# A two-layer decoder trunk on one core: other order of work where the last input projection hands over to the output projection

## The chip, the cores and the metric

One core of a Trainium2 chip. The engines are TensorE (PE, matmuls, with weight loads shown as PEld), VectorE (DVE), ScalarE (ACT), GpSimd (POOL) and SyncE (SP); data come and go over 16 DMA engines, which SP, ACT and POOL feed. The metric is the device time of one execution in microseconds, as the median of several runs. The kernel before takes 2347.03 us (three runs, 2346.84 to 2348.25).

## What is computed

Two layers on 512 tokens of width 2048, in float32. Layer A is a gated MLP with a causal mixer over chunks of 128 tokens. Layer B, in which the change lies, is attention with forget gates and 16 heads of width 128. Cut to layer B (`j` is the cumulated log forget gate):

```
h = rms_norm(x) * g
q, k, v, z, f = split(h @ w_in)              # w_in: 2048 x (4*2048 + 16)
q, k = rms_norm(q), rms_norm(k)              # per head
cum  = cumsum(log_sigmoid(f + f_bias))       # over tokens
p    = softmax(q @ k.T / sqrt(128) + cum_q - cum_k, causal)   # per head
y    = (p @ v) * silu(z)
x    = x + y @ w_out                         # w_out: 2048 x 2048
```

## The kernel before, in words

Every large product is made in three matmuls, high times high, high times low and low times high, since each float32 operand is split into a high part (ACT, a copy into the matmul's format) and a low part (DVE, the difference). The input projection multiplies 2x2 blocks with seven half-size products, so its weights go through sums (DVE) before they are split. It is cut into units; each unit has two phases of 8 steps, and a step (`first_half`, `second_half`) is 24 or 18 matmuls of 128x512. For each step SP loads the weights into a ring (`load_step`, lines 469 and 471; in the second phase a part is a stored sum, `t_rows`), DVE adds (`sums`), ACT makes the high part (`high`, line 737), DVE the low part (`low`, line 1686), PE multiplies (lines 1224 to 1226) and counts the step in the semaphore `step_done`.

The last unit (`u == NUT - 1`) is followed by the output projection of layer B. That one runs over 8 pairs of heads (`p`), four column blocks (`f`) and two halves of the tokens (`th`): `half_block(p, f, th)` is 12 matmuls, six for each head of the pair (lines 1610 to 1612), into the PSUM pairs `pP` (th 0) and `pX` (th 1). SP loads its weights in tiles of 128x512 (`load2`, line 499) into a ring of four; ACT and DVE split them (`split2`, lines 1168 and 2147); DVE adds each half block to the residual rows in `accb` (`add_half`, line 2159), which are loaded once (line 550, 1 MB each, four of them).

Between the half blocks PE works on the heads of the next pair. One head goes through these stages, each of which waits for the one before:

- PE `score` (three rows of blocks) and `score_last` (the fourth, into a bank that must first be read): line 1477
- DVE `row_logits` and `last_row_logits` (adds the forget row `cum_row`, takes the row minimum): lines 2046, 2054
- ACT `exps` and `last_exp`: lines 1093, 1100
- PE `turn_probs` and `turn_last` (transposes, lines 1510, 1519), copied out by ACT `probs_turned`, `last_turned` (lines 1107, 1113)
- PE `attend` (line 1533), DVE `row_scales` and `gate_head` (line 2074), PE `turn_yb` (line 1541)
- ACT `y_high_b` (line 1121) and DVE `y_low_b` (line 2081), the operands of the half blocks

Heads 0 and 1 have no half blocks to lie between. Head 0 runs, one stage behind a step, in the last phase of the last unit; head 1 and the first stage of head 2 come after the last step. Also there DVE ends the last unit (`sums_end`: `cA`, `e`, `eU`, which read PSUM and set `c21_ready` and `c12_ready`) after ACT has copied `pP` out (`end_leave`).

Each engine executes its list in the order in which it is written by hand, and waits on semaphores. POOL issues the loads of what the heads read: `load_qkT(h)` (512 KB, line 680), `load_vz(p)` (two of 512 KB for a pair, line 685) and `load_cum(h)` (256 KB, line 676). All loads for heads 0 to 3 are issued when the first phase of the last unit is over:

```
            pool.wait_ge(step_done, step_of(NUT - 1, 1, 0))
            load_qkT(0)
            load_vz(0)
            load_qkT(1)
            load_qkT(2)
            load_qkT(3)
            load_vz(1)
```

`step_of(NUT - 1, 1, k)` as a bound of `step_done` means that step k - 1 of the last phase is done.

Of the kernel before, what the change touches and what calls it, by code (L numbers as in the profile page):

```python
# [35 lines left out]
def build_trunk(nc, x, a_norm_g, a_w_in, a_v_norm_g, a_w_s, a_b_s, a_w_out,  # L36
# [17 lines left out]
    R = 4  # L54
# [43 lines left out]
    with ExitStack() as ctx:  # L98
# [261 lines left out]
        def step_of(u, ph, k):  # L360
            return (u * 2 + ph) * KP + k
# [65 lines left out]
        def _(sp):  # L427
# [113 lines left out]
            for u in range(UB, NUT):  # L541
                for ph in range(2):
                    for k in range(KP):
                        if step_of(u, ph, k) >= STEPS + 3:
                            load_step(u, ph, k)
                        if u == NUT - 1 and ph == 1 and k >= 6:
                            for e in range(2):
                                f = 2 * (k - 6) + e
                                sp.wait_ge(step_done, step_of(u, 1, 3 * (k - 6) + 3))
                                sp.dma_start(accb[f][:, :, :], x2_dram[f, :, :, :]).then_inc(accb_loaded[f], 16)  # L550
            sp.wait_ge(lo1_ready, STEPS + NB_U * 2 * KP - 2)
            for i in range(2 * NF * NP):
                load2(i)
            for f in range(NF):
                for th in range(2):
                    sp.wait_ge(half_added, (NP - 1) * 2 * NF + 2 * f + th + 1)
                    sp.dma_start(out_t[:, 2 * th:2 * th + 2, f * FB:(f + 1) * FB],
                                 accb[f][:, 2 * th:2 * th + 2, :]).then_inc(out_stored, 16)
# [4 lines left out]
        def _(pool):  # L563
# [129 lines left out]
            load_cum(1)  # L693
            pool.wait_ge(step_done, step_of(NUT - 1, 1, 0))
            load_qkT(0)
            load_vz(0)
            load_qkT(1)
            load_qkT(2)
            load_qkT(3)
            load_vz(1)  # L700
            for h in range(H):
                if h == 3:
# [13 lines left out]
        def _(act):  # L716
# [406 lines left out]
            for u in range(UB + 1, NUT):  # L1123
                b = u - UB
                turns = KIND[b] == "vz" and KIND[b - 1] == "qk"
                for ph in range(2):
                    for k in range(KP):
                        if ph == 0 and k > 0:
                            store_t2(u, k - 1)
                        elif ph == 1 and k == 0:  # L1130
                            store_t2(u, KP - 1)
                        high(u, ph, k)
                        if ph == 0:
                            if k == 0:
                                end_leave(u - 1)
                                if u - 1 > UB and KIND[b - 2] == "qk" and KIND[b - 1] == "vz":
                                    qk_turned(turns_before(u) - 1)
                            elif KIND[b - 1] == "vz":
                                if k <= 2:
                                    v_scale_b(u - 1, k - 1)  # L1140
                                elif k <= 4:
                                    z_tanh(u - 1, k - 3)
                                elif k == 7 and b == 2:
                                    wf_high()
                            elif k <= 4:
                                qk_square(turns_before(u) // 4, u - 1, QK_ORDER[k - 1])
                            if b == 3 and k == 0:
                                forget_log()
                        else:
                            if k == 0:  # L1150
                                middle_leave(u)
                            if turns and 5 <= k:
                                qk_turned(turns_before(u) + k - 5)
                            if u == NUT - 1:
                                if k == 3:
                                    exps(0)
                                elif k == 4:
                                    last_exp(0)
                                elif k == 5:
                                    probs_turned(0)  # L1160
                                elif k == 6:
                                    last_turned(0)

            def split2(i):
                act.wait_ge(w_loaded[i % R], (B0 + i) // R * 16 + 16)
# [7 lines left out]
                act.activation(qkT_of(h)[:, 0, :], pX[:, 0, :], ACT.Copy)  # L1173
                act.activation(qkT_of(h)[:, 1, :], pX[:, 1, :], ACT.Copy, scale=gk_col).then_inc(qkT_out, 1)

            y_high_b(0)
            end_leave(NUT - 1)
            exps(1)
            last_exp(1)
            split2(0)  # L1180
            split2(1)
            probs_turned(1)
            last_turned(1)
            split2(2)
            exps(2)
            y_high_b(1)
            split2(3)
            for p in range(1, NP + 1):
                e, o, m = 2 * p, 2 * p + 1, 2 * NF * (p - 1)
                for i in range(2 * NF):  # L1190
# [28 lines left out]
        def _(pe):  # L1219
# [330 lines left out]
            for u in range(UB + 1, NUT):  # L1550
                b = u - UB
                for k in range(KP):
                    first_half(u, k)
                for k in range(KP):
                    second_half(u, k)
                    if KIND[b] == "vz" and KIND[b - 1] == "qk" and 3 <= k < 7:
                        h = turns_before(u) + k - 3
                        if k == 3:
                            pe.wait_ge(c11_ready, u + 1)
                            pe.wait_ge(qk_normed, h + 4)  # L1560
                        else:
                            pe.wait_ge(qkT_out, h)
                        turn_head(h, u - 1, pR)
                    elif b == 2:
                        if k == 2:
                            forget_rstd(u)
                        elif 3 <= k < 6:
                            forget((range(0, 3), range(3, 6), range(6, KP))[k - 3])
                    elif u == NUT - 1:
                        if k == 1:  # L1570
                            score(0)
                        elif k == 2:
                            score_last(0)
                        elif k == 3:
                            turn_probs(0)
                        elif k == 4:
                            turn_last(0)
                        elif k == 5:
                            attend(0)
            turn_yb(0)  # L1580
            score(1)
            score_last(1)
            turn_probs(1)
            score(2)
            turn_last(1)
            attend(1)
            turn_yb(1)


            def half_block(p, f, th):  # L1590

                m = (p * NF + f) * 2 + th
                if m == 0:
# [5 lines left out]
                if f == 0 and th == 1 and 2 <= p < 6:  # L1599
                    pe.wait_ge(qkT_out, H - HG + p - 1)  # L1600
                dst = (pP, pX)[th]
                for k in range(2):
                    n = (p * NF + f) * 2 + k
                    pe.wait_ge(lo_ready, B0 + n + 1)
                    pe.wait_ge(yl_ready, 2 * p + k + 1)
                    y = y_of(2 * p + k)
                    for t in range(2):
                        c = (2 * th + t) * P
                        a, b = y[:, 0, c:c + P], y[:, 1, c:c + P]
                        pe.matmul(dst[:, t, :], a, w2_hi[:, n % R, :], start=(k == 0), stop=False)  # L1610
                        pe.matmul(dst[:, t, :], a, w2_lo[:, n % R, :], start=False, stop=False)  # L1611
                        mm = pe.matmul(dst[:, t, :], b, w2_hi[:, n % R, :], start=False, stop=(k == 1))  # L1612
                    if th == 1:
                        mm.then_inc(tile2_used, 1)
                if th == 0:
                    mm.then_inc(half_done, 1)

            for p in range(1, NP + 1):
                e, o = 2 * p, 2 * p + 1
                if 1 < p < NP:  # L1620
                    score(e)
                if 3 <= p < 7:
# [1 line left out]
                    pe.wait_ge(half_added, 2 * NF * (p - 1))  # L1624
                    pe.wait_ge(qk_normed, H)
                    turn_head(h, NUT - 1, pX)
                half_block(p - 1, 0, 0)
                if p < NP:
                    score_last(e)
                    score(o)  # L1630
                half_block(p - 1, 0, 1)
                if p < NP:
                    score_last(o)
                    turn_probs(e)
# [20 lines left out]
        def _(dve):  # L1655
# [428 lines left out]
            for u in range(UB + 1, NUT):  # L2084
# [29 lines left out]
                for k in range(KP):  # L2114
# [18 lines left out]
                        elif k == 7:  # L2133
                            forget_leave()
                    elif u == NUT - 1:
                        if k == 3:
                            row_logits(0)
                        elif k == 4:
                            last_row_logits(0)
                        elif k == 6:  # L2140
                            row_scales(0)
                        elif k == 7:
                            gate_head(0)

            def split2(i):
                dve.wait_ge(hi_ready, B0 + i + 1)
# [11 lines left out]
                o = accb[f][:, 2 * th:2 * th + 2, :]  # L2158
                dve.tensor_tensor(o, (pP, pX)[th], o, ALU.add).then_inc(half_added, 1)

            y_low_b(0)
            row_logits(1)
            last_row_logits(1)
            sums_end(NUT - 1)
            split2(0)
            split2(1)
            row_logits(2)
            row_scales(1)
            gate_head(1)
            split2(2)  # L2170
            y_low_b(1)
            split2(3)
            for p in range(1, NP + 1):
                e, o, m = 2 * p, 2 * p + 1, 2 * NF * (p - 1)
                for i in range(2 * NF):
# [53 lines left out]
```

## Time and profile before

| | |
|---|---|
| median of three runs | 2347.03 us (2346.84 to 2348.25) |
| profiled execution | 2346.57 us, its span 2344.7 us |
| PE busy | 2273.9 us (97%) |
| DVE busy | 1631.0 us (70%) |
| ACT busy | 1066.8 us (45%) |
| mean granted TensorE clock | 0.994 |
| DMA | 477.62 MB, mean 204 GB/s |
| last phase of the last unit | about 2012.1 to 2056.8 us |

The span runs from the first to the last event of the profiler; the execution's own time has 1.9 us more. All positions below are microseconds from the span's start. A granted clock of 1.00 is 2.4 GHz, 0.50 is 1.2 GHz. A matmul's listed time is longer than its distance to the next one, since matmuls are pipelined: at the full clock 128x512 is listed with 0.39 us, and the next starts 0.23 us later. A "q" behind an engine's name is its queue of issued DMAs.

### The profile page before, as it was taken

What the parts mean: (1) busy time and instruction counts of PE and PEld (TensorE: products, weight loads), DVE (VectorE), ACT (ScalarE), POOL (GpSimd) and SP (SyncE); (2) the same over time, 40 slices, a digit from 0 to 9 for tenths busy, and PEclk for the clock granted to TensorE, in tenths of its full rate; (3) what the DMA queues carried; (4) which work ended last, traced back from release to release, by engine and by line L of the source; (5) the groups of instructions that cost most, each with busy time, mean ns of one, the idle gap of its engine ahead of it and who ended that gap; (6) DMA issues with size and microseconds to landing.
All of it is one profiled execution on the core that took longest, in us unless ns stands there. A gap on an engine that the chain in (4) does not pass through costs nothing.

```text
span 2344.7 us, 26585 instructions
## 1 busy us (share of the span) xinstructions
PE 2273.9 (97%) x10413; PEld 1859.3 (79%) x10413; DVE 1631.0 (70%) x1718; ACT 1066.8 (45%) x1337; POOL 156.1 (7%) x210
## 2 busy tenths in 40 slices
PE   6999999999999999989999999999999999999999
PEld 5777887888888878878888877878777877778887
DVE  7778778877877887754222468875977777567665
ACT  5755545454544545453222535443454454344432
POOL 0011011000000000000000000110110100120000
PEclk9999999999999999999999999999999999999999
DMA  7678777776777777675444467685686687934323
GB/s 239 232 242 275 236 252 243 236 242 211 252 233 225 222 240 236 224 216 163 107 116 113 121 144 189 196 288 160 190 276 208 213 274 228 310 120 155 109 93 117
DMA packets 233132, 477.62 MB, mean 204 GB/s; under 512 B 19888, under 2 KB 26592, under 8 KB 231984
## 3 DMA queue, kind: packets, MB, share of 16 engines
q1 hardware_dynamic: 191056, 366.53, 52.0%
q0 software_dynamic: 18816, 67.42, 8.3%
q10 hardware_dynamic: 23136, 41.98, 4.7%
q8 instruction: 82, 1.34, 0.3%
q14 instruction: 42, 0.34, 0.0%
HBM read 394.03 MB, written 81.95 MB: 203 GB/s over the span
## 4 chain that ended last, share of the span: by engine, by line
PE 69%; DVE 13%; DMA 8%; issue 7%; ACT 3%; SPq 0%; ACTq 0%; POOL 0%; DVEq 0%; POOLq 0%
PE ps L1224 14%; PE ps L1226 14%; PE ps L1225 14%; DVE u_lo L1686 6%; PE ps L1387 5%; PE ps L1388 5%; PE ps L1389 5%; DMA raw<-in_b_w_in_dram 4%; DVE raw L1662 3%; PE ps L1610 2%; PE ps L1612 2%; PE ps L1611 2%; DMA raw<-t_rows 1%; PE ps L1533 1%; PE ps L1477 1%
## 5 line engine op out<-in xcount | busy, mean ns | idle before, releaser
L737 ACT ACTIVATE u_hi<-raw 128x1536 fp32r<-128x1536 f32 (+1 forms) x302 | 510.3, 1690 | 737.5 <-PE ps L1226 661.1
L1686 DVE TENSOR_TENSOR u_lo<-raw,u_hi 128x1536 fp32r<-128x1536 f32 (+1 forms) x302 | 606.2, 2007 | 241.8 <-ACT u_hi L737 241.0
L1224 PE MATMUL ps<-u_hi,x1h 128*128 128x512 f32 x1280 | 509.6, 398 | 36.6 <-DVE u_lo L1686 32.0
L1225 PE MATMUL ps<-u_lo,x1h 128*128 128x512 f32 x1280 | 501.6, 392 | 0.0
L1226 PE MATMUL ps<-u_hi,x1l 128*128 128x512 f32 x1280 | 501.5, 392 | 0.0
L1224 PE MATMUL ps<-u_hi,x2h 128*128 128x512 f32 x960 | 379.9, 396 | 2.7 <-DVE u_lo L1686 2.1
L1226 PE MATMUL ps<-u_hi,x2l 128*128 128x512 f32 x960 | 374.7, 390 | 0.0
L1225 PE MATMUL ps<-u_lo,x2h 128*128 128x512 f32 x960 | 374.4, 390 | 0.0
L1224 PEld LDWEIGHTS ps<-u_hi,x1h 128*128 128x128 f32 x1280 | 242.1, 189 | 111.0 <-DVE u_lo L1686 52.6
L1226 PEld LDWEIGHTS ps<-u_hi,x1l 128*128 128x128 f32 x1280 | 242.0, 189 | 51.7
L1225 PEld LDWEIGHTS ps<-u_lo,x1h 128*128 128x128 f32 x1280 | 242.1, 189 | 48.1
L1883 DVE TENSOR_TENSOR w_lo<-w_raw,w_hi 128x512 fp32r<-128x512 f32 x128 | 88.3, 691 | 212.4 <-ACT w_hi L953 212.4
L1662 DVE TENSOR_TENSOR raw<-raw 128x1024 f32<-128x1024 f32 x160 | 195.1, 1219 | 42.0 <-DMA raw<-in_b_w_in_dram 41.9
L1224 PEld LDWEIGHTS ps<-u_hi,x2h 128*128 128x128 f32 x960 | 180.7, 188 | 41.1 <-DVE u_lo L1686 4.6
L1226 PEld LDWEIGHTS ps<-u_hi,x2l 128*128 128x128 f32 x960 | 180.5, 188 | 37.9
L1225 PEld LDWEIGHTS ps<-u_lo,x2h 128*128 128x128 f32 x960 | 180.8, 188 | 36.4
L953 ACT ACTIVATE w_hi<-w_raw 128x512 fp32r<-128x512 f32 x128 | 80.4, 630 | 210.9 <-PE ps L1389 208.9
L1387 PE MATMUL ps<-w_hi,yhl 128*128 128x512 f32 x448 | 175.5, 392 | 0.0
L1389 PE MATMUL ps<-w_hi,yhl 128*128 128x512 f32 x448 | 174.4, 389 | 0.0
L1388 PE MATMUL ps<-w_lo,yhl 128*128 128x512 f32 x448 | 174.3, 389 | 0.0
L1664 DVE TENSOR_TENSOR raw<-raw 128x512 f32<-128x512 f32 x160 | 111.1, 694 | 39.9 <-DMA raw<-t_rows 39.9
L1671 DVE TENSOR_TENSOR t<-raw 128x512 f32<-128x512 f32 x160 | 110.6, 691 | 13.6 <-DMA t_rows<-t 9.1
(236 smaller groups left out, 2525.2 us busy)
## 6 DMA issues: line engine op xcount, KB each, us to landing
raw<-in_a_w_in_dram SPq DMA_DIRECT2D x280, 512.0 KB, 4.4
raw<-in_b_w_in_dram SPq DMA_DIRECT2D x184, 512.0 KB, 5.0
t_rows<-t ACTq DMA_DIRECT2D x160, 256.0 KB, 4.8
raw<-t_rows SPq DMA_DIRECT2D x160, 256.0 KB, 4.5
w_raw<-in_a_w_out_dram SPq DMA_DIRECT2D x128, 256.0 KB, 2.9
w_raw<-in_b_w_out_dram SPq DMA_DIRECT2D x64, 256.0 KB, 2.8
vz<-vz_rows POOLq DMA_DIRECT2D x16, 512.0 KB, 5.6
t<-yT_rows SPq DMA_DIRECT2D x28, 256.0 KB, 3.3
```

What stands on the lines that cost most here:

```text
L737: act.activation(u_hi[:, u_of(g), 0:n, :], raw_of(g)[:, 0:n, :], ACT.Copy).then_inc(hi1_ready, 1)
L1224: pe.matmul(dst[:, t, :], a, u_hi[:, s, pos, :], start=first, stop=False, skip_group_check=more)
L1225: pe.matmul(dst[:, t, :], a, u_lo[:, s, pos, :], start=False, stop=False, skip_group_check=more)
L1226: mm = pe.matmul(dst[:, t, :], b, u_hi[:, s, pos, :], start=False, stop=last, skip_group_check=more)
L1387: pe.matmul(ps[S][:, t, :], a, w_hi[:, s, :], start=start, stop=False)
L1388: pe.matmul(ps[S][:, t, :], a, w_lo[:, s, :], start=False, stop=False)
L1389: mm = pe.matmul(ps[S][:, t, :], b, w_hi[:, s, :], start=False, stop=stop)
L1662: dve.tensor_tensor(m[:, 0:2, :], m[:, 0:2, :], m[:, 1:3, :], ALU.add).then_inc(t_ready, 1)
L1664: dve.tensor_tensor(m[:, 1, :], m[:, 3, :], m[:, 2, :], ALU.add).then_inc(t_ready, 1)
L1671: dve.tensor_tensor(t2[:, q % 2, :], raw_of(g)[:, 0, :], raw_of(g)[:, 2, :], ALU.add)\
L1686: dve.tensor_tensor(u_lo[:, u_of(g), 0:n, :], raw_of(g)[:, 0:n, :], u_hi[:, u_of(g), 0:n, :].bitcast(F32), ALU.subtract).then_inc(lo1_read ...
L1883: dve.tensor_tensor(w_lo[:, i % R, :], w_raw[:, i % R, :], w_hi[:, i % R, :].bitcast(F32), ALU.subtract).then_inc(lo_ready, 1)
```

## The change

It leaves the set of operations as it is and alters their order and their waits. SP loads `accb` after the last weights of the unit, one behind each of the first four tiles of the output weights. POOL spreads its loads over the steps. ACT, PE and DVE take head 0 a step or two earlier and begin head 1 within the phase. The first two half blocks are split by heads: the part of head 0 is put between the stages of head 1.

```diff
@@ SP
-                        if u == NUT - 1 and ph == 1 and k >= 6:
-                            for e in range(2):
-                                f = 2 * (k - 6) + e
-                                sp.wait_ge(step_done, step_of(u, 1, 3 * (k - 6) + 3))
-                                sp.dma_start(accb[f][:, :, :], x2_dram[f, :, :, :]).then_inc(accb_loaded[f], 16)
             sp.wait_ge(lo1_ready, STEPS + NB_U * 2 * KP - 2)
+            sp.wait_ge(step_done, step_of(NUT - 1, 1, 6))
             for i in range(2 * NF * NP):
                 load2(i)
+                if i < R:
+                    sp.dma_start(accb[i][:, :, :], x2_dram[i, :, :, :]).then_inc(accb_loaded[i], 16)
@@ POOL
             pool.wait_ge(step_done, step_of(NUT - 1, 1, 0))
             load_qkT(0)
+            pool.wait_ge(step_done, step_of(NUT - 1, 1, 1))
             load_vz(0)
-            load_qkT(1)
-            load_qkT(2)
-            load_qkT(3)
+            for h in range(1, HG):
+                pool.wait_ge(step_done, step_of(NUT - 1, 1, 2 * h))
+                load_qkT(h)
+            pool.wait_ge(step_done, step_of(NUT - 1, 1, KP - 1))
             load_vz(1)
@@ ACT, in the steps of the last phase
                                 elif k == 5:
                                     probs_turned(0)
+                                    last_turned(0)
                                 elif k == 6:
-                                    last_turned(0)
+                                    y_high_b(0)
@@ ACT, after them
-            y_high_b(0)
-            end_leave(NUT - 1)
-            exps(1)
-            last_exp(1)
+            act.wait_ge(step_done, step_of(NUT - 1, 1, KP - 1))
             split2(0)
             split2(1)
+            exps(1)
+            end_leave(NUT - 1)
+            last_exp(1)
             probs_turned(1)
             last_turned(1)
             split2(2)
+            split2(3)
+            y_high_b(1)
             exps(2)
-            y_high_b(1)
-            split2(3)
@@ PE, in the steps of the last phase
                         elif k == 4:
                             turn_last(0)
+                            attend(0)
                         elif k == 5:
-                            attend(0)
-            turn_yb(0)
-            score(1)
-            score_last(1)
-            turn_probs(1)
-            score(2)
-            turn_last(1)
-            attend(1)
-            turn_yb(1)
+                            turn_yb(0)
+                        elif k == 6:
+                            score(1)
+                        elif k == 7:
+                            score_last(1)
@@ PE, half blocks (k runs over heads, only the part with head 1 counts half_done)
-            def half_block(p, f, th):
+            def half_block(p, f, th, heads=range(2)):
+            turn_probs(1)
+            half_block(0, 0, 0, (0,))
+            turn_last(1)
+            half_block(0, 0, 1, (0,))
+            attend(1)
+            score(2)
+            turn_yb(1)
             for p in range(1, NP + 1):
...
-                half_block(p - 1, 0, 0)
+                if p == 1:
+                    score_last(e)
+                half_block(p - 1, 0, 0, range(p == 1, 2))
                 if p < NP:
-                    score_last(e)
+                    if p > 1:
+                        score_last(e)
                     score(o)
-                half_block(p - 1, 0, 1)
+                half_block(p - 1, 0, 1, range(p == 1, 2))
@@ DVE, in the steps of the last phase: row_logits(0) at k 2 (was 3), last_row_logits(0) at 3 (4),
   row_scales(0) at 4 (6), gate_head(0) at 5 (7), y_low_b(0) at 6 (after), row_logits(1) at 7 (after)
@@ DVE, after them
-            y_low_b(0)
-            row_logits(1)
+            split2(0)
+            split2(1)
             last_row_logits(1)
             sums_end(NUT - 1)
-            split2(0)
-            split2(1)
+            row_scales(1)
+            split2(2)
+            split2(3)
+            gate_head(1)
+            y_low_b(1)
             row_logits(2)
-            row_scales(1)
-            gate_head(1)
-            split2(2)
-            y_low_b(1)
-            split2(3)
```

## Rows read from the trace of the kernel before

**Rows 1.** The page, part 1: busy time, share of the span and instructions

```profile
PE 2273.9 (97%) x10413; PEld 1859.3 (79%) x10413; DVE 1631.0 (70%) x1718; ACT 1066.8 (45%) x1337; POOL 156.1 (7%) x210
```

**Rows 2.** Windows: length, busy by engine (count), then clock, DMA share, GB/s

```profile
2020.30:2081.40 61.10, 52.36 (x246) 39.46 (x245) 28.93 (x61) 23.08 (x48) 4.76 (x8) 0.94 0.70 239
2029.90:2034.40 4.50, 4.50 (x14) 3.50 (x15) 2.64 (x6) 3.12 (x7) 0.00 (x0) 0.62 0.97 287
2064.80:2068.60 3.80, 3.77 (x10) 1.77 (x10) 1.79 (x4) 0.00 (x0) 0.00 (x0) 0.55 0.73 264
```

**Rows 3.** Timeline of PE, head 0's score_last: start, duration, [idle before it, releaser]

```profile
2029.86 0.70 PE L1477 MATMUL ps<-qkT 128*128 128x256 f32 x2 [3.23 <-DVE nmin L2046]
```

**Rows 4.** Chain that ended last, last phase: start, us, what

```profile
2016.12 10.69 DMA raw<-t_rows
...
2035.26 10.76 DMA raw<-t_rows
```

**Rows 5.** Timelines of POOL and of SP's queue: start, time of the issues, what

```profile
2012.62 0.53 POOL L680 DMA_DIRECT2D qkT<-qkT_rows  x1 [6.02 <-PE ps L1226]
...
2016.24 1.51 POOL L685 DMA_DIRECT2D vz<-vz_rows  x2
...
2030.15 1.08 SPq L550 DMA_DIRECT2D accb<-x_rows  x2
...
2046.57 2.69 SPq L499 DMA_DIRECT2D w_raw<-in_b_w_out_dram  x4
```

**Rows 6.** Windows, DMA at its fullest and in a tail

```profile
2012.60:2026.80 14.20, 14.04 (x62) 10.69 (x60) 5.94 (x5) 4.26 (x3) 5.14 (x8) 1.00 1.00 363
...
2044.00:2046.00 2.00, 2.00 (x13) 1.73 (x12) 0.00 (x0) 0.00 (x0) 0.00 (x0) 1.00 0.03 6
```

**Rows 7.** Timeline of PE at the full clock, one piece of each kind

```profile
2041.34 0.48 PE L1224 MATMUL ps<-u_hi,x2h 128*128 128x512 f32 x1
...
2045.54 2.39 PE L1533 MATMUL ps<-vz,probs_T 128*128 128x128 f32 x20
...
2076.53 1.08 PE L1477 MATMUL ps<-qkT 128*128 128x512 f32 x2
...
2078.56 0.47 PE L1610 MATMUL ps<-w_hi,y_s 128*128 128x512 f32 x1
...
2081.41 0.59 PE L1477 MATMUL ps<-qkT 128*128 128x256 f32 x2
...
2081.89 1.04 PE L1510 MATMUL ps<-ident,probs 128*128 128x128 f32 x8
2082.69 0.47 PE L1610 MATMUL ps<-w_hi,y_s 128*128 128x512 f32 x1
...
2094.84 2.39 PE L1533 MATMUL ps<-vz,probs_T 128*128 128x128 f32 x20
2097.07 0.60 PE L1541 MATMUL ps<-ident,yb 128*128 128x128 f32 x4
2097.43 0.48 PE L1610 MATMUL ps<-w_hi,y_s 128*128 128x512 f32 x1
```

**Rows 8.** Timelines of PE, ACT and DVE: from turn_yb to logits, piece by piece

```profile
2072.43 0.66 PE L1541 MATMUL ps<-ident,yb 128*128 128x128 f32 x4 [1.22 <-DVE yb L2074]
...
2073.13 0.60 ACT L1121 ACTIVATE y_s<-ps 128x512 fp32r<-128x512 f32 x1 [1.53 <-PE ps L1541]
...
2073.76 0.69 DVE L2081 TENSOR_TENSOR y_s<-ps,y_s 128x512 fp32r<-128x512 f32 x1 [0.78 <-ACT y_s L1121]
...
2029.12 0.68 DVE L2046 CUSTOM_DVE_ANT_0 probs<-ps,cum_row 128x512 f32<-128x512 f32 x1
2029.72 0.08 DVE L2046 DVE_READ_ACCUMULATOR2_ANT nmin<- 128x1 f32 x1
```

**Rows 9.** Windows around two idle times of PE of a little over 2 us

```profile
125.00:131.00 6.00, 3.96 (x18) 3.27 (x18) 5.97 (x5) 4.47 (x7) 1.47 (x2) 1.00 0.61 198
1641.80:1648.50 6.70, 4.53 (x14) 3.54 (x14) 6.58 (x7) 4.18 (x5) 0.03 (x1) 0.75 0.52 155
```

More of the change, by code:

```diff
@@ L1601, in half_block @@
                 dst = (pP, pX)[th]
-                for k in range(2):
+                for k in heads:
                     n = (p * NF + f) * 2 + k
@@ L1614, in half_block @@
                         mm.then_inc(tile2_used, 1)
-                if th == 0:
+                if th == 0 and 1 in heads:
                     mm.then_inc(half_done, 1)
+            turn_probs(1)
[5 more added lines that the diff above has]
+            turn_yb(1)
             for p in range(1, NP + 1):
@@ L2135, in _ @@
                     elif u == NUT - 1:
-                        if k == 3:
+                        if k == 2:
                             row_logits(0)
+                        elif k == 3:
+                            last_row_logits(0)
                         elif k == 4:
-                            last_row_logits(0)
+                            row_scales(0)
+                        elif k == 5:
+                            gate_head(0)
                         elif k == 6:
-                            row_scales(0)
+                            y_low_b(0)
                         elif k == 7:
-                            gate_head(0)
+                            row_logits(1)
             def split2(i):
```

## The prediction

> **What bounds the kernel now.** I read the page's busy times first: TensorE is busy for 97% of the span [rows 1], so a change pays only where TensorE idles or runs at its lower clock. Next came windows over the code that the diff touches. The stretch that matters begins with score(0), at 2020.30, and ends where score_last(3) begins, at 2081.41; on both sides of it the two programs do the same work in the same order. In these 61.1 us TensorE is busy 52.36 [rows 2], so 8.7 are idle. Two windows inside it have a granted clock of 0.62 over 4.5 us and 0.55 over 3.8 us [rows 2]: each costs its length times the missing share, 4.5 x 0.38 = 3.8 x 0.45 = 1.7 us, 3.4 together.
>
> Then the timeline and the chain, for causes. The largest idle, 3.23 us, is head 0's score_last waiting for the logits of score(0) [rows 3]. VectorE was late because row_logits(0) is written behind the low part of step 3, and behind sums that wait for a t_rows load which took 10.69 us [rows 4]. A second load of 10.76 us stands later in the chain [rows 4]. At both times the DMA is full of what the heads need: from 2012.62 POOL issues eight pieces of 512 KB, 4.19 MB, by 2017.8, and at 2030.15 SP puts 2 MB of accb ahead of the weights of the last step [rows 5]; the stretch after the first burst runs at share 1.00 and 363 GB/s [rows 6]. The other idles lie after the last step, where head 1 goes from engine to engine with nothing beside it.
>
> **The sum, part by part.** No matmul is added or removed, so I sum TensorE's work in the stretch from distances between starts at the full clock [rows 7] and add what must still be waited for.
>
> - Four scores: 2078.56 - 2076.53 = 2.03 each, 8.12.
> - Six steps (2 to 7): 2045.54 - 2041.34 = 4.20 each, 25.20.
> - Three score_last: 2081.89 - 2081.41 = 0.48 each, 1.44.
> - Two turn_probs: 2082.69 - 2081.89 = 0.80 each, 1.60; two turn_last, a quarter as many blocks, 0.20 each, 0.40.
> - Two attends: 2097.07 - 2094.84 = 2.23 each, 4.46; two turn_yb: 2097.43 - 2097.07 = 0.36 each, 0.72.
> - The first two half blocks: 2081.41 - 2078.56 = 2.85 each, 5.70, the same when cut in four (a cut costs at most the 0.1 us by which the first matmul of a piece is listed longer).
>
> That is 47.64 of 61.11 us: 13.5 are lost now (8.7 idle, 3.4 clock, the rest the ramps at each stop).
>
> *Loads a step apart.* Now 512 KB for head 0 come at 2012.6, the first vz pair a step later, then qkT 1, 2, 3 at the ends of steps 1, 3 and 5. Beside 0.79 MB of weights for each step of 4.2 us (188 GB/s) and 0.52 MB every second step (62 GB/s) the DMA has room under its 363 GB/s; only the step with the vz pair, 0.79 + 1.05 MB, needs 5.1 us for 4.2, and the ring of three carries that over. accb leaves the phase. So I take both long raw loads as gone, and with row_logits(0) one step earlier the idle of 3.23 and the clock fall behind it. If the loads stay late, 3.23 + 1.7 = 4.9 us are not gained. Attend(0) now follows step 4 and turn_yb(0) step 5; gate_head(0) stands on VectorE ahead of the sums of step 7 and the low part of step 6, which have a whole step on TensorE to be made in. On ACT y_high_b(0) holds high(7) until turn_yb(0) is done; step 6 and score(1), 6.2 us, cover that. I cost both at nothing; without the cover each would stop TensorE for its own length, 1 to 2 us.
>
> *Head 1 closer.* score(1) and score_last(1) lie after steps 6 and 7, so logits and exponents of head 1 hide behind step 7, and sums_end behind the half blocks of head 0. Two waits remain or appear:
>
> (a) turn_probs(1) follows score_last(1) at once and needs last_row_logits(1). From the start of score_last some 0.65 us pass to its listed end, then a VectorE operation of at most 0.68 [rows 8] and the hand-over; less the 0.48 that TensorE is busy this leaves 0.7 to 0.9. I take 0.8.
>
> (b) score_last(2) now follows turn_yb(1) directly and waits for row_logits(2), which on VectorE stands behind y_low_b(1), which waits for ACT's y_high_b(1), which waits for turn_yb(1). Before, head 0's half of the half block lay there. From the start of turn_yb [rows 8]: 2073.76 - 2072.43 = 1.33 to y_low_b, 0.69 less the 0.08 by which VectorE's operations overlap, then 0.60 + 0.08 for the first logits, 0.06 to TensorE (read 2029.72 + 0.08, start 2029.86 [rows 3, 8]): 2.68. Less turn_yb's 0.36, 2.3 us of idle. This is what is late next; half_block of head 1 behind it waits for the same y_low_b(1).
>
> Does the clock fall after (b)? An idle of 2.04 us around 126 left it at 1.00, one of 2.17 in the window from 1641.8 was followed by a lower clock, 0.75 over that window [rows 9]. The nearer row to 2.3 is the second, so I take a fall, 1.7 us; the other end is nothing.
>
> New length: 47.6 + 0.8 + 2.3 + 1.7 = 52.4, against 61.1: 8.7 us less, or 10.4 with no fall.
>
> *The new waits at queues.* SP waits for the end of step 5, about 2042.8 in the new course, then issues four weight tiles and four accb in turn (5.24 MB). POOL issues qkT 3 at the same time and, behind its wait for step 6 (2047.4), vz 1, the forget row of head 2 and qkT 4; both of the latter are queued behind that wait. ACT's added wait, for step 6, is over by the time that high(7) is done. Behind split2(1) stand exps(1) and end_leave on ACT; behind split2(2) and (3) stand gate_head(1) and turn_yb(1). If bytes move in the order of issue at 363 GB/s, with 1 us to start, tile 1 has 2.1 MB up to it (2049.6, needed near 2052); tile 3 has 4.72 MB, 13.0 us, 2056.9, needed by 2060.4; the forget row has 7.08 MB, 19.5 us, 2063.4, needed at 2064.9. A tail as at 2044 to 2046, where at 6 GB/s hardly a byte moved and the load was not yet in [rows 4, 6], adds up to 2.5. So this costs 0 to 1 us, and I take 0.
>
> **A rule against it.** The t_rows load issued at 2016.12 landed 10.69 us later [rows 4], when about all of POOL's 4.19 MB had gone as well: six of its pieces, 3.15 MB, were issued ahead of it and two just behind, and a share of half the DMA would have brought a step's 0.79 MB in 1.58/0.363 = 4.4 us plus the start. Order of issue fits better. The Trainium skill ("DMA: Bandwidth & Descriptors", Queues, rings and completion order) says that each DMA engine takes turns between the queues that have work. By that rule, as an estimate, this load should have landed some 4 us earlier than it did, so the trace speaks against it here; what the rule would do to the changed kernel is rival 1.
>
> **The rivals.**
>
> 1. *The queues share equally.* Then POOL's 1.83 MB from 2047.4 slow SP's tiles: SP has moved 1.13 MB by then, 1.83 more in the 10.1 us of sharing, and the last 1.76 at full rate, so tile 3 lands at 2063.4, 3.0 us after it is needed. gate_head(1) and turn_yb(1) wait: 8.7 - 3.0 = 5.7 us gained, 2341.3. For it: tiles queue behind accb. Against it: the paragraph above.
> 2. *The raw loads stay late* and the idle of 3.23 with its clock fall returns: 8.7 - 4.9 = 3.8 gained, 2343.2. For it: head 0's 1.6 MB still come within two steps. Against it: 3.7 MB of the 6.3 that competed (4.19 and 2.1) are moved out of the first five steps.
> 3. *Slower.* The place is split2(3) ahead of gate_head(1). If all of POOL's pieces pass first, 6.55 MB, and the rate is that of the second clock window, 264 GB/s [rows 2], tile 3 lands at 2042.8 + 1 + 24.8 + 2.5 = 2071.1, 10.7 late: 8.7 - 10.7, a loss of 2, 2349. It decides from a landing after 2069. For it: 5 MB now stand in one queue just before use. Against it: the order of issue that the raw loads showed, and 363 GB/s when the DMA was full.
> 4. *The change does not do what it says*, with gain and loss in (a), (b) and the tiles cancelling: about 2347. Every new gap is priced above at a few us, so this is least likely.
>
> **How the numbers follow.** The profiled execution took 2346.57, 0.46 below the median of the runs shown; the difference is taken from the median: 2347.03 - 8.7 = 2338.3, with 2336.6 for no clock fall. Chances: forecast 0.66, rival 1 0.17, rival 2 0.08, rival 3 0.04, rival 4 0.05. The range goes from 2336.0 (no fall, and the waits 0.6 shorter) to 2342.5, which takes in rival 1; the likeliest case alone is 2336 to 2340.5. About 0.2%, 4.7 us, is what this measurement can tell from no change: faster than that is below 2342.3, the forecast and most of rival 1 and some of 2, 0.85; within it 0.11; slower 0.04.
>
> **What would show it.** In the changed profile: score_last(0) starts at once after step 2, with no lowered clock there; no t_rows load of 10 us in the phase; a wait of about 0.8 us ahead of turn_probs(1), released by the logits; a wait of about 2.3 us at score_last(2), released by VectorE's minimum, and behind it the clock at 0.5 or not; turn_yb(1) without a wait. The distance from score(0) to score_last(3) should be 50.7 to 52.4 us. I would be wrong if turn_yb(1) waits for gate_head behind a late tile, if row_logits(2) waits for its forget row, or if a step of the phase still waits for its raw load.

## The result, and the profile after

The changed kernel takes 2342.56 us (median of 20 runs, 2339.07 to 2346.10), the kernel before 2346.88 in 20 runs beside it. The ratio is 0.9982, with a 95% interval of 0.9975 to 0.9989: 4.3 us less, where 8.7 were forecast. The profiled execution of after took 2346.03 and has a span of 2344.1, so it is one of the longer ones; what follows reads the passage alone, from the start of score(0) to the start of score_last(3).

The passage took 61.11 us before [rows 2]; the forecast was 50.7 to 52.4. The page's busy line of after, against [rows 1]:

```profile
PE 2277.2 (97%) x10413; PEld 1860.9 (79%) x10413; DVE 1631.8 (70%) x1718; ACT 1067.2 (46%) x1337; POOL 154.8 (7%) x210
```

Windows of after, the whole passage first (columns as in [rows 2]: length, busy by engine, clock, DMA share, GB/s):

```profile
2021.14:2080.83 59.69, 52.31 (x247) 40.34 (x246) 29.30 (x61) 22.99 (x47) 7.90 (x13) 0.91 0.71 253
2048.00:2068.00 20.00, 16.86 (x83) 12.69 (x81) 7.54 (x16) 6.56 (x16) 3.67 (x6) 0.91 1.01 390
2056.97:2060.75 3.78, 3.78 (x15) 3.09 (x16) 2.89 (x3) 2.43 (x5) 0.69 (x2) 0.58 1.01 393
2072.91:2077.91 5.00, 5.00 (x11) 3.33 (x12) 1.60 (x5) 1.78 (x6) 0.00 (x0) 0.50 0.45 160
```

It is 1.4 us shorter, not 8.7. TensorE idles 59.69 - 52.31 = 7.4 us in it, and two windows again have a low clock, 0.58 and 0.50 (1.00 is 2.4 GHz, 0.50 is 1.2): 3.78 x 0.42 = 1.6 and 5.00 x 0.50 = 2.5 us. With the work of 47.6 that is 59.1; the half microsecond left is not placed. Where the idle lies, in the timeline of PE (start, duration, what, [idle before it, releaser]):

```profile
2027.31 0.59 PE L1478 MATMUL ps<-qkT 128*128 128x256 f32 x2
...
2056.97 1.42 PE L1511 MATMUL ps<-ident,probs 128*128 128x128 f32 x8 [2.01 <-ACT probs L1093]
...
2070.23 0.66 PE L1542 MATMUL ps<-ident,yb 128*128 128x128 f32 x4 [3.35 <-DVE yb L2081]
...
2072.91 1.22 PE L1478 MATMUL ps<-qkT 128*128 128x256 f32 x2 [2.02 <-DVE nmin L2053]
```

The first row has no bracket: score_last(0), which waited 3.23 us before [rows 3], starts at once. The other three rows are all the waits that the passage has. The last is step (b), 2.0 where 2.3 were forecast. The first of the three is turn_probs(1), 2.0 where (a) had 0.8, and released by ACT's exps instead of VectorE's logits. The middle one, 3.35 us at turn_yb(1), the forecast did not have. What ACT did before the two new ones (timeline of ACT, split2(1) and split2(3)):

```profile
2054.60 0.63 ACT L1169 ACTIVATE w_hi<-w_raw 128x512 fp32r<-128x512 f32 x1 [5.64 <-DMA w_raw<-in_b_w_out_dram]
...
2067.78 0.63 ACT L1169 ACTIVATE w_hi<-w_raw 128x512 fp32r<-128x512 f32 x1 [5.58 <-DMA w_raw<-in_b_w_out_dram]
```

ACT stood 5.64 us before tile 1, with exps(1) written behind it, and 5.58 before tile 3. The chain that ended last says the same for tile 3 (start, us, what):

```profile
2046.31 1.36 SPq L551
2047.72 20.04 DMA w_raw<-in_b_w_out_dram
2067.78 0.64 ACT w_hi L1169
2068.48 0.57 issue
2069.05 1.13 DVE yb L2081 x4
2070.23 0.67 PE ps L1542 x4
```

One load of 256 KB is 20.04 us of the path. From there the path goes over split2(3), gate_head(1) and turn_yb(1), as the prediction had it for rival 1. The DMA view of after, of the instants at which tiles 0, 1 and 3, a piece of vz 1 and the forget row were issued, in this order (engine, KB, us from issue to landing):

```profile
w_raw<-in_b_w_out_dram SPq DMA_DIRECT2D x1, 256.0 KB, 3.5
w_raw<-in_b_w_out_dram SPq DMA_DIRECT2D x1, 256.0 KB, 9.9
w_raw<-in_b_w_out_dram SPq DMA_DIRECT2D x1, 256.0 KB, 20.0
vz<-vz_rows POOLq DMA_DIRECT2D x1, 512.0 KB, 8.9
cum_row<-cum_rows POOLq DMA_DIRECT2D x1, 256.0 KB, 12.6
```

Tile 3 was issued at 2047.72 and landed at 2067.7. The vz piece was issued at 2048.59, after it, and landed at 2057.5; the forget row was issued at 2050.10 and landed at 2062.7. So what POOL issued later came in 10.2 and 5.0 us earlier: across the two queues, bytes did not move in the order of issue. Within SP's queue the eight loads landed in the order in which they were issued, from 2047.3 to 2070.9.

### The profile page after: what moved, and what is told of

Read it like the earlier page. It is cut to its first block, busy times and chain, and to the rows that moved or that the text cites. A ratio compares the mean times of both kernels' runs of the same rounds, so it can differ in the third digit from the quotient of the medians.

```text
span 2344.1 us, 26587 instructions
## 1 busy us (share of the span) xinstructions
PE 2277.2 (97%) x10413; PEld 1860.9 (79%) x10413; DVE 1631.8 (70%) x1718; ACT 1067.2 (46%) x1337; POOL 154.8 (7%) x210
## 4 chain that ended last, share of the span: by engine, by line
PE 68%; DVE 13%; DMA 8%; issue 7%; ACT 3%; SPq 0%; ACTq 0%; POOL 0%; DVEq 0%; POOLq 0%
PE ps L1225 14%; PE ps L1227 14%; PE ps L1226 13%; DVE u_lo L1693 5%; DMA raw<-in_b_w_in_dram 5%; PE ps L1388 4%; PE ps L1389 4%; PE ps L1390 4%; DVE raw L1669 3%; PE ps L1607 2%; PE ps L1609 2%; PE ps L1608 2%; PE ps L1534 1%; DVE t L1678 1%; PE ps L1478 1%
```

## Experiments

The theory: tiles 1 and 3 are late because each stands behind pieces of accb in SP's queue, while POOL's queue moves beside it; the rest of the forecast holds. The rivals: the waits are a mishap of one execution; the loads a step apart are at fault; the new order of the engines is at fault. Times are medians beside runs of the kernel before on the same chip.

| kernel | passage, us | waits of PE in it | median, us (before) | ratio, 95% |
|---|---|---|---|---|
| before | 61.11 | many | | |
| changed | 59.69 | 2.0, 3.4, 2.0 | 2342.56 (2346.88) | 0.9982 (0.9975 to 0.9989) |
| changed, again | 58.08 | 0.9, 3.3, 2.0 | 2343.18 (2346.07) | 0.9993 (0.9983 to 1.0003) |
| tiles first | 50.74 | 0.6, 2.0 | 2337.50 (2346.07) | 0.9964 (0.9953 to 0.9975) |
| tiles first, again | 52.47 | 0.6, 2.1 | 2337.66 (2345.28) | 0.9966 (0.9953 to 0.9980) |
| accb in the phase | 56.79 | 3.5, 2.0 | 2341.01 (2346.07) | 0.9981 (0.9972 to 0.9990) |
| POOL at once | 58.37 | 4.2, 0.6, 2.0 | 2341.82 (2346.07) | 0.9982 (0.9974 to 0.9991) |
| POOL held | 51.62 | 1.4, 2.0 | 2339.15 (2347.99) | 0.9961 (0.9947 to 0.9975) |
| loads only | 55.24 | 1.8, 1.2, 1.2, 0.6 | 2341.27 (2347.99) | 0.9971 (0.9957 to 0.9986) |
| order only | 59.72 | 2.7 and 2.6, 0.6, 2.0 | 2343.75 (2347.99) | 0.9978 (0.9968 to 0.9989) |
| tiles first, chain (b) | 53.92 | 0.6, 2.6, 0.9 | 2338.97 (2347.99) | 0.9957 (0.9942 to 0.9973) |
| all | 48.68 | 0.6 | 2334.10 (2345.28) | 0.9954 (0.9942 to 0.9966) |
| all, (a) | 47.92 | none | 2335.52 (2345.28) | 0.9959 (0.9946 to 0.9972) |

A passage is read from one profiled execution, a median from 6 to 20. Outside the passage the profiled spans reach from 2278.7 (tiles first) to 2286.7 us (POOL held), before 2283.6 and after 2284.4, and not by kernel; so passages are compared with passages, and a median may differ by a few us from what its passage says.

**The changed kernel again.** No edit.

> The changed kernel once more, for how far its passage (start of score(0) to start of score_last(3), 59.7 us in the first profile, 61.1 before) varies. Theory T (output tiles 1 and 3 land late because they are queued behind accb, and POOL's pieces share the DMA with them): turn_yb(1) waits again by 2 to 4 us and turn_probs(1) by 1.5 to 2.5; passage 57 to 61, time 3 to 6 us below before. Rival V (that wait was a mishap of one execution): no wait ahead of turn_yb(1), passage 51 to 53.

PE's waits in its passage (line, releaser: us in total, times, longest):

```profile
PE ps L1542 <- DVE yb L2081: 3.3, 1, 3.3
PE ps L1478 <- DVE nmin L2053: 2.0, 1, 2.0
PE ps L1511 <- ACT probs L1093: 0.9, 1, 0.9
```

The wait at turn_yb(1) is there again at the same size, so it is no mishap. Tile 1 came after 8.8 us instead of 9.9, and turn_probs(1) waited 0.9 instead of 2.0, less than the 1.5 to 2.5 expected: that wait hangs on how soon tile 1 lands. The interval of these runs takes in 1, so even the changed kernel's own gain is at the edge of what they can tell.

**Tiles first.** SP alone: the four tiles, then the four accb.

```diff
                 load2(i)
-                if i < R:
-                    sp.dma_start(accb[i][:, :, :], x2_dram[i, :, :, :]).then_inc(accb_loaded[i], 16)
+                if i == R - 1:
+                    for f in range(NF):
+                        sp.dma_start(accb[f][:, :, :], x2_dram[f, :, :, :]).then_inc(accb_loaded[f], 16)
```

> The changed kernel with one edit: SP issues the four output tiles first and the four accb loads behind them, the same bytes. Theory T: tile 3 lands by 2051, the waits of exps(1) and turn_yb(1) for tiles go; turn_probs(1) waits 0.8 us, score_last(2) 2.0 to 2.4; passage 50.7 to 52.5, 7 to 9 us below the changed kernel in its passage and 3 to 7 us in time. Rival F (9 MB in 24 us are too much in any order): something else is late, accb or head 2's forget row, and the passage stays over 57.

The waits that are left, and windows of the passage and of the stretch behind (b):

```profile
PE ps L1479 <- DVE nmin L2054: 2.0, 1, 2.0
PE ps L1512 <- DVE nmin L2062: 0.6, 1, 0.6
```

```profile
2015.36:2066.10 50.74, 48.10 (x246) 37.64 (x245) 29.13 (x61) 22.57 (x45) 7.90 (x13) 1.00 0.78 284
2060.62:2065.62 5.00, 5.00 (x22) 3.51 (x23) 3.40 (x12) 2.94 (x9) 0.91 (x2) 1.00 1.03 384
```

Tiles 0, 1 and 3 in the DMA view, as shown above for the changed kernel:

```profile
w_raw<-in_b_w_out_dram SPq DMA_DIRECT2D x1, 256.0 KB, 3.0
w_raw<-in_b_w_out_dram SPq DMA_DIRECT2D x1, 256.0 KB, 6.0
w_raw<-in_b_w_out_dram SPq DMA_DIRECT2D x1, 256.0 KB, 7.7
```

Tile 1 now takes 6.0 us from its issue instead of 9.9, tile 3 7.7 instead of 20.0. With nothing else changed the passage is 50.74, its two waits are (a) and (b) alone, and the median is 8.6 us under before's. It is the forecast without a fall of the clock (50.7), and so close partly by luck: the two waits are 0.5 us shorter than forecast, and 0.5 us are lost elsewhere. The order within SP's queue, by itself, is enough to take the loss away. The forget row of head 2 landed at 2059.5, 0.4 us before row_logits(2) could use it; that cover is thin.

**Tiles first, again.** No further edit; it asks whether the clock falls behind (b).

> The second experiment once more (tiles ahead of accb), beside the two that build on it. Passage 50.7 to 52.5 again: waits of 0.6 us at turn_probs(1) and 2.0 us at score_last(2); 0 or 1.7 us more by whether the clock falls behind the second. Rival: the 50.7 was a lucky execution, and the forget row of head 2, which landed 0.4 us before it was needed, now comes late: passage 53 to 56.

```profile
2018.34:2070.81 52.47, 49.75 (x247) 38.45 (x245) 29.29 (x61) 23.00 (x47) 7.90 (x13) 0.97 0.79 284
2063.68:2068.68 5.00, 5.00 (x14) 3.06 (x15) 2.49 (x8) 2.38 (x8) 0.35 (x1) 0.66 1.03 383
```

This time it fell (a mean of 0.66 over 5 us, 1.7 us), after an idle of 2.1 where the run above had 2.0: the passage is the forecast's 52.4. Both ends of the forecast occur.

**accb in the phase.** SP's part of the change undone.

```diff
             sp.wait_ge(lo1_ready, STEPS + NB_U * 2 * KP - 2)
-            sp.wait_ge(step_done, step_of(NUT - 1, 1, 6))
             for i in range(2 * NF * NP):
                 load2(i)
-                if i < R:
-                    sp.dma_start(accb[i]...)
```
(and the block of before, with two accb in steps 6 and 7 each, is back)

> The changed kernel with SP's part undone: accb is loaded where it was before, within the last phase. Theory T: no late tile (2 MB less in front of them); the weights of step 7 come some us later as before, but POOL's pieces are now apart, so at most 1 us of wait there; passage 51 to 54. Rival F: passage over 57, with a step of the phase waiting for its raw load.

The passage missed what was expected (51 to 54), and no step of the phase waits, so the rival does not hold either. The timeline of ACT shows why:

```profile
2054.75 0.63 ACT L1171 ACTIVATE w_hi<-w_raw 128x512 fp32r<-128x512 f32 x1 [7.97 <-DMA w_raw<-in_b_w_out_dram]
```

Two of the accb (2 MB) are still ahead of the tiles in the queue; now the first tiles are late, and turn_probs(1) waits 3.5 us. It does not separate the theories, but it shows the same cause from another side: what is late follows what stands ahead of it.

**POOL at once.** POOL's part undone: all its loads are issued from the first step on, so that none of vz and qkT 1 to 4 moves beside the tiles; SP's order is that of the changed kernel.

```diff
-            pool.wait_ge(step_done, step_of(NUT - 1, 1, 1))
             load_vz(0)
             for h in range(1, HG):
-                pool.wait_ge(step_done, step_of(NUT - 1, 1, 2 * h))
                 load_qkT(h)
-            pool.wait_ge(step_done, step_of(NUT - 1, 1, KP - 1))
             load_vz(1)
```

> The changed kernel with POOL's part undone: all loads of heads 0 to 3 issued at the end of the first phase. If the spread is what removed the wait of 3.2 us at head 0: the raw load of step 4 lands near 2027 and step 3 or 4 waits 2 to 3 us, with a fall of the clock; in return vz 1 and qkT 3 (1.6 MB) no longer share with the tiles, so tile 3 lands 3 to 4 us earlier; passage 58 to 61. If the earlier row_logits(0) alone removed it: no wait in the phase and a passage of 56 to 58.

Tile 3 at its issue, in the DMA view, and the step that waited, in PE's timeline:

```profile
w_raw<-in_b_w_out_dram SPq DMA_DIRECT2D x1, 256.0 KB, 11.9
```

```profile
2030.71 0.50 PE L1222 MATMUL ps<-u_hi,x2h 128*128 128x512 f32 x1 [4.19 <-DVE u_lo L1690]
```

Two readings. Tile 3 stands behind as much accb as in the changed kernel, yet lands after 11.9 us instead of 20.0, where 3 to 4 us less were expected, and turn_yb(1) does not wait: POOL's pieces were the other 8 us. And a step in the phase waits 4.2 us, since raw loads again took 10.5 to 12.8 us: spreading POOL's loads is what removed that kind of wait.

**POOL held.** POOL issues the forget row of head 2, then holds vz 1 and the pieces behind it until tile 3 is split.

```diff
-            pool.wait_ge(step_done, step_of(NUT - 1, 1, KP - 1))
+            pool.wait_ge(last_logits, 1)
+            load_cum(2)
+            pool.wait_ge(hi_ready, B0 + 4)
             load_vz(1)
...
-                if h + 2 < H:
+                if 0 < h and h + 2 < H:
```

> The changed kernel with one edit: POOL issues head 2's forget row and then holds vz 1 and qkT 4 (1.6 MB) back until tile 3 has been split on ACT. SP's order stays. Theory T with shared queues: tile 3 lands 13 to 16 us after its issue (18 and 20 in the two profiles of the changed kernel, 11.9 with no POOL piece beside it), so turn_yb(1) waits 0 to 1 us instead of 3.3; passage 54 to 57. By order of issue POOL's pieces stand behind tile 3 anyway: it lands as late as before, 18 to 20 us, passage 58 to 60.

Tile 3 in the DMA view, and PE's waits in the passage:

```profile
w_raw<-in_b_w_out_dram SPq DMA_DIRECT2D x1, 256.0 KB, 13.4
```

```profile
PE ps L1480 <- DVE nmin L2055: 2.0, 1, 2.0
PE ps L1513 <- ACT probs L1095: 1.4, 1, 1.4
```

Better than expected: 51.62, no wait at turn_yb(1) although SP's queue is as in the changed kernel, and only tile 1 still costs something at turn_probs(1). So it takes both, accb ahead and POOL beside.

The three runs with this order of SP let the landing be counted. From the issue of tile 0 to the landing of tile 3 SP moves 4.19 MB (four tiles, three accb). It took 15.1 us with POOL at once, where nothing of POOL's landed in that time (277 GB/s), 16.4 with POOL held, beside the 0.79 MB of qkT 3 and a forget row (304 GB/s by the sum), and 23.9 in the changed kernel, where what landed from POOL's up to there (qkT 3 and 4, the two pieces of vz 1, the forget rows of heads 2 and 3) is 2.62 MB (285 GB/s). So about 290, within 5%, comes out each time when the landed bytes of both queues are added, whichever was issued first. The DMA itself moved 343, 351 and 357 GB/s in these stretches; the difference is bytes of loads that landed later.

**Loads only.** Before's order on TensorE, ACT and VectorE; POOL spread, and SP with tiles first.

> The kernel before with the loads alone changed (POOL's spread, accb behind the unit's last weights, tiles ahead of accb); the order on PE, ACT and DVE is the old one. If the loads alone remove the stalls of the last phase: the wait of 3.2 us at head 0, the first clock fall and the wait of 0.5 us at step 6 go, head 1's waits after the phase stay: passage 55 to 57, 3 to 5 us below before. Rival: row_logits(0) behind the low part of step 3 still stops score_last(0), by 1.5 to 2.5 us: passage 57 to 60.

```profile
PE ps L1478 <- DVE eU L1758: 1.8, 1, 1.8
PE ps L1511 <- ACT probs L1094: 1.2, 1, 1.2
PE ps L1542 <- DVE yb L2075: 1.2, 1, 1.2
PE ps L1478 <- DVE y_s L2082: 0.6, 1, 0.6
```

The waits in PE's view are those of head 1, after the last step; score_last(0)'s 3.23 [rows 3] is gone without moving a stage. The loads alone are worth 5.9 us of passage.

**Order only.** The changed kernel's order on the three engines, both queues as before.

> The kernel before with the new order on PE, ACT and DVE alone; both loads as before (POOL all at once, accb within the phase). With the loads unspread step 4 waits 3 to 5 us for its low part with a clock fall, accb ahead of the tiles delays exps(1) by 0 to 4 us: passage 57 to 62, so no gain or at most 4 us. If order alone were enough: passage 51 to 54.

```profile
PE ps L1224 <- DVE u_lo L1692: 5.3, 2, 2.7
PE ps L1477 <- DVE nmin L2052: 2.0, 1, 2.0
PE ps L1510 <- DVE nmin L2060: 0.6, 1, 0.6
```

Two steps of the phase wait for their low parts, 5.3 us together. The order alone is worth 1.4 us; with the loads spread and the tiles first it adds 55.24 - 50.74 = 4.5. In these passages the two parts together give more (10.4) than one by one (1.4 + 5.9). The medians do not bear that out: 4.2 us for the order and 6.7 for the loads one by one, 8.6 and 7.6 together. Whether each part needs the other is not shown.

**Tiles first, and the chain of (b).** On VectorE row_logits(2) ahead of y_low_b(1), so that (b)'s chain is shorter, and on TensorE score(3) ahead of head 1's part of the half block.

```diff
             gate_head(1)
-            y_low_b(1)
             row_logits(2)
+            y_low_b(1)
...
                 if p == 1:
                     score_last(e)
+                    score(o)
...
```

> Tiles ahead of accb as in the second experiment, and the wait at score_last(2) attacked: VectorE makes row_logits(2) ahead of y_low_b(1), and TensorE takes score(3) ahead of head 1's part of the first half block. If that wait is the chain from turn_yb(1) over ACT and VectorE that was summed: the 2.0 us fall to 0.2 to 0.6, passage 48.6 to 49.4 against 50.7, time 1 to 3 us below the second experiment. If it only moves to the half block or to score(3): passage 50 to 51, same time.

A miss: (b) became 2.6 instead of nearly nothing. The timeline of VectorE names the cause:

```profile
2064.11 0.69 DVE L2054 CUSTOM_DVE_ANT_0 probs<-ps,cum_row 128x512 f32<-128x512 f32 x1 [3.12 <-DMA cum_row<-cum_rows]
```

The forget row of head 2, which had 0.4 us to spare with the tiles first, is late as soon as it is wanted earlier. A wait of 0.9 at score_last(3) came from row_logits(3), now behind add_half(0).

**All.** To the above: the forget row of head 2 ahead of qkT 2 in POOL's list, and add_half(0) behind row_logits(3).

```diff
             for h in range(1, HG):
+                if h == 2:
+                    pool.wait_ge(last_logits, 1)
+                    load_cum(2)
                 pool.wait_ge(step_done, step_of(NUT - 1, 1, 2 * h))
                 load_qkT(h)
...
```

> Tiles first, head 2's forget row issued ahead of qkT 2 instead of behind vz 1, row_logits(2) ahead of y_low_b(1), score(3) ahead of head 1's part of the half blocks, and row_logits(3) ahead of the first add_half. If the late row is what spoilt the reordering of the chain (2.6 us of wait in that run): no wait over 0.4 us at score_last(2) and score_last(3), passage 48.3 to 49.2, time 1 to 3 us below tiles first. If the chain itself is the limit: a wait of 1.5 us or more stays there, passage 50 to 51.

```profile
PE ps L1515 <- DVE nmin L2065: 0.6, 1, 0.6
```

One wait is left in the passage, (a), and it is 48.68. But a wait of 1.0 us has come up right behind its end, which tiles first does not have (timeline of PE, at a turn_last):

```profile
2073.83 0.41 PE L1524 MATMUL ps<-ident,probs 128*128 128x128 f32 x2 [0.99 <-ACT probs_T L1111]
```

So the passage flatters this kernel: from score(0) to the start of score_last(4), one pair of heads further, it takes 79.53 us and tiles first 80.36, so that 0.8 of the 2.1 us remain.

**All, and (a).** Head 0's parts of the two half blocks ahead of turn_probs(1) and turn_last(1) instead of behind them.

```diff
-            turn_probs(1)
             half_block(0, 0, 0, (0,))
-            turn_last(1)
+            turn_probs(1)
             half_block(0, 0, 1, (0,))
+            turn_last(1)
```

> As the one before, and head 0's parts of the half blocks moved ahead of turn_probs(1) and of turn_last(1), so that the 0.6 us of wait at turn_probs(1) has work beside it. By the sum: passage 47.7 to 48.4, with no wait over 0.3 us. Rival: ACT has not copied pP out (end_leave stands behind exps(1)), so the half block waits instead, passage 48.3 to 49.2 as before it.

```profile
2017.35:2065.27 47.92, 47.88 (x246) 37.61 (x245) 27.95 (x59) 21.84 (x43) 7.90 (x13) 1.00 0.77 284
```

No wait is left in the passage, and it is 47.92 where the sum of the work gave 47.64. The wait of 1.0 us behind it is still there; up to score_last(4) this kernel takes 78.50, 1.9 us less than tiles first. In time the last two kernels are not told apart from each other or from tiles first; both intervals lie below that of the changed kernel, and so below before.

## Why the prediction was wrong, and where it held

*The step that failed is "The new waits at queues"*, costed at 0, with "A rule against it", which was to carry it. It took the bytes to move in the order of issue, so that tile 3 would be in at 2056.9, about 14 us after the first tile's issue; it took 23.9. POOL's pieces issued behind tile 3 landed ahead of it, and with those pieces away the same queue of SP needed 15.1. With its tail the forecast's count, 14 to 16.5 us, fits that case and the one with POOL held (16.4), and not the changed kernel.

The Trainium skill ("DMA: Bandwidth & Descriptors", Queues, rings and completion order) has each DMA engine take turns between the queues with work. Here the trace agrees with it in that both queues moved at once: between 2053.2 and 2064.6 accb 1 and 2 and tiles 1 and 2 landed from SP's queue, 2.62 MB, and vz 1, a forget row and qkT 4 from POOL's, 1.83 MB, at 390 GB/s together. The shares were not equal, as rival 1 had them. The row on which the rule was rejected, a raw load of 10.69 us [rows 4], said only that this load had been slow. It had been read as order of issue because the bytes issued ahead fitted. That reading was off in two places: six of POOL's pieces, 3.15 MB, had landed by then and not about all of its 4.19 MB, and by the estimate's own figures the load is 5.3 us late (10.69 less 4.4 and 1), not some 4. And 0.79 MB of SP's that lands while 3.15 MB of POOL's do fits as well a queue that gets less than its half. The trace of before held a small sign against order of issue, in its DMA view (the second piece of vz 1, issued at 2017.0, and a raw load, issued at 2019.8):

```profile
vz<-vz_rows POOLq DMA_DIRECT2D x1, 512.0 KB, 13.9
raw<-in_b_w_in_dram SPq DMA_DIRECT2D x1, 512.0 KB, 10.6
```

The raw load, issued 2.8 us later, landed 0.5 us earlier. A reading that is to throw out a rule should have been tested on a load that was issued early and one that was issued late at the same time.

*Rival 1 was the case that came*, in the place and the path, and its size was near: 3.0 us at turn_yb(1), measured 3.35 and 3.3. The size is partly luck. Its own figures add up to 2062.3 for tile 3 (2047.4, 10.1 and 1.76/0.363), not 2063.4; and counted from score(0), tile 3 landed 3.5 us later than it said (46.6 against 43.1), while turn_yb(1) wanted it about as much later. It lacked three things. Tile 1 is late too, and exps(1) stands behind split2(1) on ACT: 2.0 (in the second execution 0.9) at turn_probs(1) instead of 0.8. POOL, released by the earlier last_row_logits(1), issued a second forget row and qkT 5 from 2056.59 on, 0.79 MB that its sum did not hold. And behind the longer wait at turn_probs(1) the clock fell once more, 1.6 us. Rival 2's raw loads did not stay late, and tile 3 landed 1.3 us short of rival 3's point of decision, 2069; with tile 1 and the second fall beside it the passage was only 1.4 us shorter than before's.

*The work sum* held: 47.64, and 47.92 where nothing waits. *Loads a step apart* held. VectorE's waits for t_rows between 2012 and 2056 are, in after's waits,

```profile
DVE raw L1671 <- DMA raw<-t_rows: 1.5, 2, 1.0
```

and before they were (both rows: releaser, us in total, times, longest)

```profile
DVE raw L1664 <- DMA raw<-t_rows: 15.2, 4, 7.1
```

From score(0) to score(1) the changed kernel took 2048.13 - 2021.14 = 26.99; the same pieces of the sum give 27.1. Up to there nothing failed, and gate_head(0) and y_high_b(0) were hidden as forecast. *(a)* is 0.6 against 0.8 where tile 1 is in time. *(b)* is 2.0 against 2.3, by the chain that was named. *The clock fall behind (b)* came in the changed kernel (2.5 us against the 1.7 taken) and in most others, but not in all; as forecast, it is the difference between 50.7 and 52.4.

By the medians the gain is 4.3 us, by the passages of the two profiled executions of the changed kernel 1.4 and 3.0. The rest is not placed; the spread outside the passage is larger than it.

What stays open is how the two queues come to their shares. In the phase, with POOL at once, SP's 0.79 MB of raw loads took 10.5 to 12.8 us beside POOL's pieces, a small share; behind accb SP had 2.62 of 4.45 MB. No run varied the size of the pieces alone.

## What to carry to other kernels

When a load is moved, count up to its landing the bytes of every queue that is active then, with those that the change releases sooner, and not only what was issued ahead of it. In one queue, put small loads that are wanted soon ahead of large ones that are wanted later: here the order of eight issues was worth 5.6 to 9.0 us of passage, and all the moved stages 1.4 to 4.5. Price a late load at every instruction that is queued behind the one that waits for it, on ACT as well as on the path that is looked at.

## What was not expected of the hardware

A load of 256 KB took 3.5 us with nothing ahead of it in its queue, and one issued 3.9 us later in the same queue took 20.0, with the DMA at 390 GB/s from 2048 to 2068. Behind single idle times of 2.0 to 2.1 us at (b) the granted clock fell to 1.2 GHz in six of the eight executions that had one (a mean of 0.50 to 0.66 over the 5 us behind it), and stayed at 2.4 in two (the first tiles first, POOL held). The length of the idle does not tell which it will be: behind 2.6 us it stayed at 1.00 in one place (order only, 2031.2 to 2035.0) and fell in another (the chain of (b), 0.68 over 5 us), and behind 1.8 us it fell to 0.57 over 4 us (loads only, from 2057.5, with an idle of 1.2 us some 3 us earlier). Outside the passage, where the programs are alike but for the last three, profiled executions differ by up to 8 us.
